# Weights loaded in two parts, a double-buffered rotation, and squares moved from GpSimd to ScalarE in a two-layer trunk

**Profiler page.** One profiled execution on the slowest core, in us unless ns is written; L12 is line 12 of the kernel. 1 busy time (PEld: TensorE's weight loads), 2 busy tenths in 40 slices (PEclk: granted clock), 3 DMA queues, 4 the chain that ended last, 5 costly groups with the idle time before them and its releaser, 6 DMA issues.

```text
span 2038.7 us, 35105 instructions; the slowest of 8 cores (2024.5 to 2038.7 us)
## 1 busy us (share of the span) xinstructions
PE 1821.0 (89%) x11190; PEld 916.2 (45%) x11380; DVE 1006.5 (49%) x1782; ACT 817.6 (40%) x1300; POOL 296.6 (15%) x287
## 2 busy tenths in 40 slices
PE   6999999789999999988898698698576999999997
PEld 2444554334444444435454354364342444444443
DVE  3355544674344443464446346446456643444447
ACT  2665555361120302464555455455462602021133
POOL 1210000510000000003332233233206000000000
PEclk9999999899999999999899799899897999999999
DMA  9624232605432442400000200200202222222004
GB/s 178 145 63 66 44 58 42 108 18 94 71 59 52 78 83 42 83 1 4 5 7 5 44 6 5 45 6 6 45 2 42 42 42 42 42 42 42 1 1 165
DMA packets 17390, 98.12 MB, mean 48 GB/s; under 512 B 3217, under 2 KB 6418, under 8 KB 11202
## 3 DMA queue, kind: packets, MB, share of 16 engines
q0 software_dynamic: 7088, 75.50, 21.0%
q1 hardware_dynamic: 10130, 20.38, 3.1%
HBM read 161.14 MB, written 8.39 MB: 83 GB/s over the span
## 4 chain that ended last, share of the span: by engine, by line
PE 77%; DVE 7%; issue 6%; ACT 3%; DMA 3%; POOL 2%; SPq 1%; DVEq 0%; ACTq 0%; POOLq 0%
PE ps L496 22%; PE ps L478 20%; PE ps L805 5%; PE ps L745 4%; PE ps L657 3%; PE ps L610 3%; PE ps L587 3%; PE ps L765 3%; PE ps L781 3%; PE ps L831 2%; DMA U<-U 2%; DVE xTs L1515 2%; PE ps L447 2%; PE ps L339 2%; DVE U L1254 1%
## 5 line engine op out<-in xcount | busy, mean ns | idle before, releaser
L478 PE MATMUL ps<-hTs,wsl 128*128 128x512 bf16 x1756 | 391.8, 380 | 12.4 <-DVE U L1275 7.2
L955 ACT ACTIVATE U<-ps 128x512 f32<-128x512 f32 x256 | 152.7, 596 | 479.5 <-PE ps L478 477.4
L496 PE MATMUL ps<-U 128*128 128x512 bf16 x1503 | 341.3, 379 | 2.3 <-issue 0.8
L1287 DVE SCALAR_TENSOR_TENSOR xTs<-ps,modv,xTs 128x512 f32<-128x512 f32 x256 | 192.1, 751 | 235.5 <-PE ps L496 235.5
L1275 DVE SCALAR_TENSOR_TENSOR U<-ps,U 128x512 bf16<-128x512 f32 x256 | 176.9, 691 | 244.4 <-ACT U L955 243.8
L1144 ACT ACTIVATE U<-ps 128x1024 bf16<-128x1024 f32 x224 | 227.1, 1023 | 157.7 <-PE ps L781 156.2
L478 PEld LDWEIGHTS ps<-hTs,wsl 128*128 128x128 bf16 x1792 | 175.7, 98 | 225.0 <-issue 17.1
L496 PEld LDWEIGHTS ps<-U 128*128 128x128 bf16 x1536 | 149.3, 98 | 180.9 <-issue 2.6
L805 PE MATMUL ps<-U 128*128 128x129 bf16 x2176 | 183.6, 226 | 11.9 <-DVE U L1544 11.0
L805 PEld LDWEIGHTS ps<-U 128*128 128x128 bf16 x2176 | 142.7, 100 | 61.8 <-issue 42.4
L781 PE MATMUL ps<-U 64*128 64x256 bf16 (+1 forms) x1152 | 114.1, 278 | 52.9 <-POOL U L1661 45.4
(11 more groups left out here) (149 smaller groups left out, 1962.3 us busy)
## 6 DMA issues: line engine op xcount, KB each, us to landing
wsl<-wblk POOLq DMA_DIRECT2D x22, 2048.0 KB, 15.7
U<-wblk POOLq DMA_DIRECT2D x7, 2048.0 KB, 16.0
wsl<-wblk POOLq DMA_DIRECT2D x11, 1024.0 KB, 13.9
outT<-xTs SPq DMA_DIRECT2D x32, 256.0 KB, 2.7
xTs<-xT SPq DMA_DIRECT2D x3, 2048.0 KB, 9.5
U<-U SPq DMA_DIRECT2D x224, 8.0 KB
xTs<-xT SPq DMA_DIRECT2D x2, 1024.0 KB, 9.0
U<-wblk POOLq DMA_DIRECT2D x2, 1024.0 KB, 13.6
```

The source lines that it names most:

```text
L478: ins = pe.matmul(B.PS[b], w1[:, k * 1024 + j * 128:k * 1024 + (j + 1) * 128], B.hT[:, k, ts_(tb)], start=(k == 0), stop=(k == 7))
L496: ins = pe.matmul(B.PS[b], w2[:, j * 1024 + dch * 128:j * 1024 + (dch + 1) * 128], B.hid[:, j, ts_(tb)], start=(j == 0), stop=(j == 7))
L955: act.activation(B.msq[j % 2], B.PS[b], AF.Square).then_inc(*T.done("msq", l, g, tb, j))
L1287: dve.scalar_tensor_tensor(B.xT[:, tb, dch, :], B.PS[b], gate[:, dch:dch + 1], B.xT[:, tb, dch, :], ALU.mult, ALU.add).then_inc(*T.done("x ...
```

**Old kernel.**

- time, median of 3: 2040.13 us
- the profiled execution: 2039.75 us, span of its slowest core 2038.7 us
- spans of the cores: 2024.5 to 2038.7 us
- TensorE busy: 1821.0 us (89%)
- VectorE, ScalarE, GpSimd busy: 1006.5, 817.6, 296.6 us
- chain that ended last: TensorE 77%, VectorE 7%, issue 6%, ScalarE 3%, DMA 3%, GpSimd 2%

**Computes.**

```python
def rmsnorm(x, g):
    y = xf * lax.rsqrt(jnp.mean(xf * xf, axis=-1, keepdims=True) + NORM_EPS)
...
def rope_partial(x, cos, sin):
    return jnp.concatenate([x1 * cos - x2 * sin, x2 * cos + x1 * sin, rest], axis=-1)
...
    q, k, v = jnp.split(h @ w_in, 3, axis=-1)
    q = rope_partial(q.reshape(B, T, H, 2, dh), cos, sin) * (dh ** -0.5)
    k = rope_partial(k.reshape(B, T, H, 2, dh), cos, sin)
...
        p = jax.nn.softmax(jnp.where(mask, s, -jnp.inf), axis=-1)
        a = p[:, :, 0] - lam * p[:, :, 1]
        outs.append(jnp.einsum('bhqk,bhkv->bhqv', a.astype(v.dtype), v[:, :, :L]))
    o = rmsnorm(o, subln_g) * (1.0 - lambda_init)
    return o.transpose(0, 2, 1, 3).reshape(B, T, D_MODEL) @ w_o
...
        h = rmsnorm(x, norm_g[i, 1]) * (1.0 + scale_c) + shift_c
        y = jnp.square(jax.nn.relu(h @ mlp_w1[i])) @ mlp_w2[i]
        x = x + gate_c * y
```

**Modification.** The attention's four weight blocks are loaded in two parts, 3/4 (q, k, V) and 1/4 (output projection), each part of pairs 2 and 3 at a step of its own. `qn`, `qp` and their semaphore become two each. `c_sq` moves onto `c_n[1]` to make room, with a wait. V groups go to the first eight steps of odd heads and to every third step; transposes go behind the values of their step. The squares of the norm at the attention's end, and those of the last two token blocks in both MLPs, are made by ScalarE in place of GpSimd. Declarations of semaphores and the clearing of both `qp` are left out of the diff below.

```diff
@@ -114,6 +114,7 @@
 SPLIT = [BIDX[b] for b in (("ada", 0, 0), ("ada", 0, 1), ("ada", 0, 2), ("glaA", 0), ("glaB", 0), ("glaA", 1), ("glaB", 1))]
+SPLIT += [BIDX[("att", p)] for p in range(4)]
 H_COUNT = {i: sum(SLOT[j] == SLOT[i] for j in SPLIT if j <= i) for i in SPLIT}
...
@@ -177,17 +178,16 @@
     for s in range(NSTEP):
         h, r = s // 36, s % 36
         if pair_at(s) is not None:
-            fill[s + LAG_TR][0].append(("tr", pair_at(s)))
+            fill[s + LAG_TR][1].append(("tr", pair_at(s)))
         if h == 7:
             continue
         if h % 2 == 0 and r % 4 < 2 and r < 32:
             fill[s][1].append(("pa", h + 1, r // 4, r % 4))
+        if h % 2 and r < 8:
+            fill[s][0].append(("v", h // 2 + 1, r))
         if h % 2 and 7 <= r < 31:
             c, t = (r - 7) // 3, (r - 7) % 3
-            if t < 2:
-                fill[s][1].append(("pa", h + 1, c, t))
-            if t != 1:
-                fill[s][t // 2].append(("v", h // 2 + 1, 2 * c + t // 2))
+            fill[s][t // 2].append(("v", h // 2 + 1, 8 + c) if t == 2 else ("pa", h + 1, c, t))
     need = {0: (0, 1), 1: (2, 3), 2: (2, 3), 3: (0, 1)}
     queue = []
     for p in range(4):
...
@@ -225,6 +225,10 @@
 NALL = len(FILL) + 3
 O_LAST = {p: max(s for s, parts in enumerate(FILL) for part in parts for item in part if item[:2] == ("o", p))
           for p in range(4)}
+
+
+PA_LAST = {h: max(s for s, parts in enumerate(FILL) for part in parts for item in part if item[:2] == ("pa", h))
+           for h in range(1, 8)}
 O_TAIL = [item[1:] for parts in FILL[NSTEP + 1:] for part in parts for item in part if item[0] == "o"]
...
@@ -403,7 +407,7 @@
 def sq_event(n, tb, k):
-    return ("psq" if n in LEAD or n == 0 and (k % 2 or tb > 1) else "sq", n, tb, k)
+    return ("psq" if n == 1 and lead_place(n, tb) < 2 or n == 0 and (k % 2 or tb > 1) else "sq", n, tb, k)
 def sq_buffer(B, n, k):
...
@@ -478,8 +482,8 @@
                     ins = pe.matmul(B.PS[b], w1[:, k * 1024 + j * 128:k * 1024 + (j + 1) * 128],
                                     B.hT[:, k, ts_(tb)], start=(k == 0), stop=(k == 7))
                 ins.then_inc(*T.done("w1", l, g, tb, j))
-                if g == 0 and p < 2 and j < 4:
-                    for k in range(2 * j, 2 * j + 2):
+                if g == 0 and p < 2 and 1 <= j < 5:
+                    for k in range(2 * j - 2, 2 * j):
                         pe_norm_step(pe, T, B, free, 1 + 2 * l, LEAD[1 + 2 * l][p + 2], k)
         blk = BIDX[("w2", l, g)]
         w2 = B.wsl[SLOT[blk]]
...
@@ -823,7 +827,10 @@
         ins.then_inc(*T.done("atr", n))
     else:
         p, j, dch = item[1:]
-        wt = B.wsl[SLOT[BIDX[("att", p)]]]
+        blk = BIDX[("att", p)]
+        wt = B.wsl[SLOT[blk]]
+        if j == 0 and dch == 0:
+            pe.wait_ge(B.hsem[SLOT[blk]], B.hval(blk))
         b = O_BANK[(p, j, dch)]
         claim(pe, T, free, b, "xa", p, j, dch)
         for hh in range(2):
...
@@ -900,6 +907,8 @@
         act.wait_ge(*T.need(*x_event(n, tb, k)))
     if sq_free(n, tb, k):
         act.wait_ge(*T.need(*sq_free(n, tb, k)))
+    elif n == 3:
+        act.wait_ge(*T.need("aqk", 7, 7))
     act.activation(sq_buffer(B, n, k), B.xT[:, tb, k, :], AF.Square).then_inc(*T.done("sq", n, tb, k))
...
@@ -953,7 +962,10 @@
                     act.wait_ge(*T.need("hid", l, g - 1, mlp_blocks(l, g - 1)[3], j + 6))
                 b = ((g * 8 + p) * 8 + j) % 4
                 act.activation(B.msq[j % 2], B.PS[b], AF.Square).then_inc(*T.done("msq", l, g, tb, j))
-                if g == 0 and p < 2 and j == 5:
+                if g == 0 and p < 2 and j < 4:
+                    for k in range(2 * j, 2 * j + 2):
+                        act_square(act, T, B, 1 + 2 * l, blocks[p + 2], k)
+                if g == 0 and p < 2 and j == 6:
                     act_rstd(act, T, B, 1 + 2 * l, blocks[p + 2])
                 if g == 0 and p < 3:
                     for k in SHIFT_AT[j]:
...
@@ -1126,9 +1138,10 @@
             act.wait_ge(*T.need("art", before_0(g, 2)))
         act.activation(B.qn0[GROUPS_0.index(g) % 2], B.PS[pa_bank(h, g)], AF.Copy).then_inc(*T.done("aqn", h, g))
         return
-    if (h, g) != (1, 0):
-        act.wait_ge(B.rotsem, 64 * (8 * h - 8 + g))
-    act.activation(B.qn, B.PS[pa_bank(h, g)], AF.Copy).then_inc(*T.done("aqn", h, g))
+    at = 8 * h - 8 + g
+    if at >= 2:
+        act.wait_ge(B.rotsem[at % 2], 64 * (at // 2))
+    act.activation(B.qn[at % 2], B.PS[pa_bank(h, g)], AF.Copy).then_inc(*T.done("aqn", h, g))
 def act_att(act, T, B):
...
@@ -1159,6 +1172,10 @@
         if n is not None:
             act.wait_ge(*T.need("aln", n))
             act.activation(B.c_rs, B.c_rs, AF.Exp, scale=-0.5).then_inc(*T.done("arstd", n))
+        for p in range(2):
+            if s == LEAD3_AT[p]:
+                for k in range(8):
+                    act_square(act, T, B, 3, LEAD[3][p], k)
         if s == LEAD3_AT[0] + 1:
             act_rstd(act, T, B, 3, 0)
         if LEAD3_AT[0] + 2 <= s < LEAD3_AT[0] + 6:
...
@@ -1541,6 +1559,8 @@
                 dve.reciprocal(B.c_r[n % 2][:, qh, :], out_bank(B, qh)[:, :, 128]).then_inc(*T.done("arc", n, qh))
             for qh in range(2):
                 dve.wait_ge(*T.need("arc", n, qh))
+                if n % 2 and n > 1:
+                    dve.wait_ge(*T.need("ass", n // 2 - 1))
                 dve.tensor_tensor(B.c_n[n % 2][:, qh], out_bank(B, qh)[:, :, 0:128],
                                   B.c_r[n % 2][:, qh, :].unsqueeze(2).broadcast_to([128, 2, 128]), ALU.mult).then_inc(
                     *T.done("an", n, qh))
...
@@ -1614,6 +1634,16 @@
 def pool_half(pool, T, B, name, half):
     i = BIDX[name]
+    if name[0] == "att":
+        if name[1] < 2:
+            pool.wait_ge(*T.need(*w_free(W_BEFORE[i])))
+        elif half:
+            pool.wait_ge(*T.need("ao", name[1] - 2, 2, 7))
+        else:
+            pool.wait_ge(*T.need("apa", 2 * name[1] - 3, 7))
+        part = slice(6144, 8192) if half else slice(0, 6144)
+        pool.dma_start(out=B.wsl[SLOT[i]][:, part], in_=B.wblk_d[i][:, part]).then_inc((B.wsem, B.hsem)[half][SLOT[i]], 16)
+        return
     if half == 0 and W_BEFORE[i] is not None:
         pool.wait_ge(*T.need(*w_free(W_BEFORE[i])))
     if name == ("glaA", 1):
...
@@ -1651,8 +1681,9 @@
 def pool_rotate_sum(pool, T, B, h, g):
-    pool.wait_ge(B.rotsem, 64 * (8 * h - 8 + g + 1))
-    pool.tensor_tensor(B.t2, B.qp, B.S_[:, ts_(g % 4)], ALU.mult).then_inc(*T.done("at2", h, g))
+    at = 8 * h - 8 + g
+    pool.wait_ge(B.rotsem[at % 2], 64 * (at // 2 + 1))
+    pool.tensor_tensor(B.t2, B.qp[at % 2], B.S_[:, ts_(g % 4)], ALU.mult).then_inc(*T.done("at2", h, g))
     pool.wait_ge(*T.need("at2", h, g))
     pool.wait_ge(*T.need("at1", h, g))
     dst = (B.q_ if g < 4 else B.k_)[h % 2]
...
@@ -1700,34 +1731,29 @@
     pool_squares(pool, T, B, 0, range(3, 4))
     pool_weights(pool, T, B, 5, m0 + 2)
     pool_squares(pool, T, B, 1, LEAD[1][0:2])
-    pool_weights(pool, T, B, m0 + 2, m0 + 3)
-    pool_squares(pool, T, B, 1, LEAD[1][2:4])
-    pool_weights(pool, T, B, m0 + 3, a0 + 2)
+    pool_weights(pool, T, B, m0 + 2, a0 + 2)
     for g in GROUPS_0:
         pool_rotate_sum_0(pool, T, B, g)
     for s in range(2, NALL):
-        for p in range(2):
-            if s == O_LAST[p] + 2:
-                pool_weights(pool, T, B, a0 + 2 + p, a0 + 3 + p)
         if s == O_LAST[2] + 2:
             pool_weights(pool, T, B, a0 + 4, a0 + 5)
         for item in fill_at(s - 3):
             if item[0] == "pa" and item[3] == 1:
                 pool_rotate_sum(pool, T, B, item[1], item[2])
+        for p in range(2):
+            if s == PA_LAST[2 * p + 1] + 4:
+                pool_half(pool, T, B, ("att", p + 2), 0)
+            if s == max(PA_LAST[2 * p + 3] + 4, O_LAST[p] + 2):
+                pool_half(pool, T, B, ("att", p + 2), 1)
         n = pair_at(s - LAG_SQ)
         if n is not None:
             pool.wait_ge(*T.need("ad", n, 1))
             if n >= 1:
                 pool.wait_ge(*T.need("ass", n - 1))
             pool.tensor_tensor(B.c_sq, B.c_d[n % 2], B.c_d[n % 2], ALU.mult).then_inc(*T.done("asq", n))
-        for p in range(2):
-            if s == LEAD3_AT[p] - 1:
-                pool_squares(pool, T, B, 3, LEAD[3][p:p + 1])
     pool.wait_ge(*T.need("aoT", 31))
     pool_weights(pool, T, B, a0 + 5, a0 + 6)
-    pool_squares(pool, T, B, 3, LEAD[3][2:4])
-    pool_weights(pool, T, B, a0 + 6, a0 + 7)
-    pool_weights(pool, T, B, a0 + 7, NBLK)
+    pool_weights(pool, T, B, a0 + 6, NBLK)
...
@@ -1736,12 +1762,13 @@
 def sp_rotate(sp, T, B, h, g):
     sp.wait_ge(*T.need("aqn", h, g))
-    if (h, g) != (1, 0):
-        sp.wait_ge(*(T.need("at2", h, g - 1) if g else T.need("at2", h - 1, 7)))
+    at = 8 * h - 8 + g
+    if at >= 2:
+        sp.wait_ge(*T.need("at2", (at - 2) // 8 + 1, (at - 2) % 8))
     else:
         sp.wait_ge(*T.need("qpz"))
     for r in (0, 8, 64, 72):
```

(15 more changed lines are left out.)

**After the run.** Change in run time: -0.71%.

The changed kernel took 2025.06 us (median of 5 runs) against 2040.13: the ratio is 0.9929, 95% interval 0.9909 to 0.9948. That is 15 us (14.5 by the ratio), where 38 were forecast. The profiled execution has a span of 2023.6 us, against 2038.7. In both traces core 2 is the slowest, so its numbers are compared directly; every later number of an execution's inside is of core 2 too.

The account below looks back on a forecast made before the run. The prediction took the attention, about 600 us, as some 87% TensorE work, with three stands for rotated keys. Its terms summed as 2040 - 36 - 3 - 3 + 4 = 2002 us, between 1985 and 2024 in 8 of 10 cases.

Parts of the forecast that it names:

- moving the V groups to the steps without other fill and the transposes behind the values should give 3 us: In the attention: V groups placed in steps without other fill, and transposes placed behind the values, would save 3 us.
- Two of three stalls at the weight loads gone, 36 us: In the attention: issuing most weight blocks away from the rotations removes two TensorE stalls of 18 us each, -36 us.
- The third stall, at the load of the second MLP's first block, stays: Late in the attention: load place and rotation are unchanged, so this stall stays; if it also went, about 1984 us.
- The first MLP, +2 us: First two token blocks: squares added to ScalarE make a group over 2.4 us against TensorE's 1.8, partly hidden; +2 us.
- The second MLP, +2 us: First two token blocks: the same added ScalarE squares, partly hidden by four banks, would cost +2 us.
- The attention's end, -3 us: At the attention's end: TensorE waits for squares, which take ScalarE about 596 ns and GpSimd 1089; -3 us.

**Why the prediction was wrong.**

The prediction was 2002 us, from 1985 to 2024. The changed kernel took 2025.06 us, a ratio of 0.9929 (0.9909 to 0.9948). It gained 15 us where 38 were forecast. The miss would have been larger but for luck: the squares of the first MLP, forecast at +2 us, gave 10.

**The step that failed: "moving the V groups to the steps without other fill and the transposes behind the values should give 3 us".** This is the main cause of the missing gain: it cost over 20 us. The prediction took the V groups' new steps, the first eight of heads 1, 3 and 5, for free room, and they weren't: in the first 12 steps of head 3 TensorE was busy for 17.90 of 18.50 us before, and with six V groups more they took 25.1 us. It didn't follow what the groups had covered where they came from either, nor see that the same lines of the diff put the q and k groups of these heads ahead of the values. Heads 1, 3 and 5 grew from 214.7 to 235.2 us. With the fill of these heads alone put back, the kernel took 1998.7 us, 24 to 26 us less than changed, and the heads 210.4 us. With only the q and k groups behind the values again and V as changed it took 2003.7 us and the heads 221.0 us.

The mechanism of the waiting: q and k groups share one PSUM bank, which VectorE frees only after it has copied the V group made before; the next q or k group starts 1.6 us after V's end. The second V group and the values used to fill that time. Now TensorE waits 1.25 us on average in front of a q or k group (26.2 us in 21 waits), with the values queued behind it. In 53 us of head 3 its busy time fell from 48.76 to 42.17 us and the stretch didn't get shorter, so the first steps' growth was never given back. With a forecast of 3 us less and 20.5 us more in the heads this term was wrong in sign and by 23 us or more. The transposes' new place gave nothing visible: with the V, q and k groups put back, heads 1 to 5 took 360.3 us, and 360.7 in the kernel before with only its weight load in two parts.

**Two of three stalls at the weight loads gone, 36 us: right in mechanism, the size off.** The waits of the scores for the rotated keys fell from 45.4 to 21.9 us. But with the load in two parts alone the kernel took 2018.1 us against 2037.5 beside it, a ratio of 0.9902: 20 us for two stalls, 10 each in place of 18. The prediction measured a stall against the usual work rate, as if the seam between two heads were otherwise free. It isn't: 8.0 us in 3 waits, 2.7 each, are left at such seams (21.9 less the longest, 13.9), and in the changed kernel TensorE still worked only 1.83 of 5 us there and the granted clock still fell to 0.57. The stands of 14.5 and 13.5 us have to be reduced by 2.7 each, which leaves 22.6 us, and the two heads that they end took 22.4 us less with the load in two parts alone. The slow clock after the stall is no gain, since it comes without the stall too: 0.50 in the five us after the seam in that kernel.

**The third stall, at the load of the second MLP's first block, stays: right.** TensorE stood for 13.6 us there before and 13.9 after; head 6 took 86.4 and 87.4 us. In the changed kernel GpSimd issues the 4 MB load at 1450.36 us, SyncE the rotation from 1451.13 on, and it lands 11.92 us after its last issue.

**The first MLP, +2 us: wrong in sign.** The first group of hidden blocks went from 71.2 to 61.1 us. With the 16 squares back on GpSimd it took 71.3 us and the kernel 2033.1 us, 8 to 10 us more than changed. The prediction counted the added load of ScalarE, whose 0.6 us squares fitted beside TensorE's work, and not what GpSimd's squares did to VectorE: two of its products took 15.23 us beside them and 1.41 us without, and TensorE stood for 8.75 us behind VectorE. The Trainium skill, in "SBUF — State Buffer", section "Who interferes with whom", says that a VectorE instruction with two SBUF inputs contends with a GpSimd instruction that reads SBUF, and that the order of issue decides which of the two is blocked. The trace agrees: GpSimd's squares had started first, and the products that were blocked are those with two SBUF inputs, while the one with an input in PSUM took 0.69 us in both. The block was longer than one GpSimd instruction of about 1.0 us: the first of the two products took 14.56 us.

**The second MLP, +2 us: nothing.** Its first hidden group took 60.6 us before and 60.9 after. ScalarE's additional work was hidden, and there was no long block to remove: GpSimd's 16 squares ran there in two parts, and the longest of VectorE's products with two SBUF inputs took 1.5 us.

**The attention's end, -3 us: right in direction, larger, and only in part by the wait that was named.** From the last exponential to the second MLP it took 45.7 us before and 39.3 after, 6.4 less. With the load in two parts alone and the squares on GpSimd it stayed at 45.6 us, so it isn't the load. The wait of TensorE for squares, which the prediction named, fell from 4.8 to 3.7 us. The wait of the last transposes for VectorE fell from 8.6 to 4.3 us, and the four products that it ends on took 4.26 us before, beside GpSimd's squares, and 1.13 us after (timeline before, then after):

```profile
1553.17 4.26 DVE L1575 SCALAR_TENSOR_TENSOR U<-U,small,gainb 128x128 bf16<-128x128 f32 x4
```

```profile
1536.94 1.13 DVE L1595 SCALAR_TENSOR_TENSOR U<-U,small,gainb 128x128 bf16<-128x128 f32 x4
```

Read from the traces, that is the same effect as in the first MLP, and the two waits together are 5.4 of the 6.4 us. No run isolates the squares here from the transposes' new place, which also changed.

**What to carry to other kernels.**

Before work is moved into idle room, check that TensorE is idle there (17.90 us busy of 18.50 is not), and look at what the work covered where it stands: if TensorE's busy time falls in a stretch and the stretch keeps its length, a wait has taken its place, and the row to look for is the idle time ahead of the group that reuses a PSUM bank. Put work that may wait for a bank behind work that needs nothing, not ahead of it. The worth of a removed stall is read by comparing its seam with another seam of the same kind, not with full work; and before squares or products are left on GpSimd "because it is idle", look at the mean times of VectorE's two-input operations beside it.

**What the hardware showed that was not expected.**

GpSimd's squares, each about 1.0 us (16 in 16.0 us), ran back to back, and a VectorE product of 0.7 us didn't get in between two of them: two such products took 15.23 us, nearly the whole run of squares. The same was seen in the kernel before (timeline of VectorE and GpSimd there):

```profile
399.27 16.00 POOL L1682 TENSOR_TENSOR U<-xTs 128x512 bf16<-128x512 f32 x16
...
401.25 15.23 DVE L1254 SCALAR_TENSOR_TENSOR U<-xTs,dvs,U 128x512 f32<-128x512 f32 x2
```

TensorE then stood still for 7.2 us, until the next VectorE product had freed a bank: in the 10 us from 410 to 420 it was busy for 2.81 us, with a granted clock of 0.75 (window of the kernel before).

```profile
410.00:420.00 10.00, 2.81 (x8) 1.05 (x8) 9.85 (x8) 3.74 (x7) 5.27 (x6) 0.75 0.26 56
```

VectorE shows as busy for 9.85 of those 10 us. A blocked instruction counts as busy here, so the page's share of busy time hides it; the mean of the group shows it, 883 ns before and 749 ns after for 128 products.
